# The first MLP matrix in seven block products too, 256 moving columns wide, and all of it ahead of the second matrix

## The chip, the cores and the metric

One NeuronCore of a Trainium2 chip runs the whole program. The metric is the device time of one execution in microseconds, from start to end. TensorE (PE) multiplies; VectorE (DVE), ScalarE (ACT) and GpSimd (POOL) do elementwise work; SyncE (SP) issues transfers.

## The reference, cut to what matters

One layer of a decoder trunk, in float32: 512 tokens, width 2048, MLP width 8192. A conformer convolution module is followed by a squared-ReLU MLP, both pre-normed and gated by a conditioning vector.

```python
h  = rms_norm(x1, norm2_g) * (1 + scale) + shift      # (512, 2048)
x2 = x1 + gate * (jnp.square(jax.nn.relu(h @ w1)) @ w2)   # w1 (2048, 8192), w2 (8192, 2048)
out = rms_norm(x2, final_g)
```

## The kernel before

Activations lie transposed: 128 features on the partitions, 512 tokens along a row. Every float32 operand is split into a rounded float32r part (`hi`) and a remainder (`lo`), and a product takes three matmuls: hi times hi, hi times lo, lo times hi. ACT writes the `hi` of a weight tile into `whi` with a copy, DVE the `lo` into `wlo` with a subtraction of two SBUF operands.

The work runs in stages: A (input matrix of the convolution), the convolution, B (its output matrix; its second half is called B1 in the code), C0 (the first 8 of the 64 hidden tiles of the MLP), and then the MLP loop. The 64 hidden tiles form 16 blocks of four (`SUB = 4`). The loop goes over `g` from 0 to 29, two `g` to a block.

- For `g >= 2`, `hidden_unit` multiplies two hidden tiles directly: per tile 16 contraction tiles times three matmuls of 512 columns, 48 matmuls. Over the loop that is 56 tiles.
- `products(g)` multiplies one block of hidden activations by half of the second matrix, as a 2x2 block product in seven products instead of eight (`PROD = 7`). Each product is 12 matmuls of 512 columns. Its right operand is a weight block or a sum of weight blocks; POOL makes the sums in place with `term` (four per `g`, 128x1024 each). Its left operand is a form of the activations (`form_part` on ACT, `form_rest` and `form_add` on DVE, kept in `dhi`, `dlo`). After each product, DVE adds the result from PSUM to totals in SBUF (`take`, 128x1024).
- Weight slots go through a ring of four (`RING = 4`): slot n+4 is split when TensorE has finished slot n. `slot_hi` is ACT's half, `slot_lo` DVE's. There are four slots for the two hidden tiles and seven for the products of a `g`.
- DVE also computes the gate of the residual with 64 multiply-and-reduce instructions (`gate`, 128x512).
- The last block of the second matrix is multiplied directly at the end, together with the totals; then come the last norm and the stores.

Each engine works through its own instructions in the order in which they are written. SP issues all transfers.

Of the kernel before, what the change touches and what calls it, by code (L numbers as in the profile page):

```python
# [13 lines left out]
P = 128  # L14
D = 2048
T = 512
# [31 lines left out]
PAIRS = 7  # L48
GATES = (2, 2, 2, 2, 2, 3, 3)
# [6 lines left out]
SLOTS_U = 2 * 2  # L56
LAST_PAIR = 2 * NSUB - 3
LAST_SLOTS = 2 * PROD + (LAST_PAIR - 1) * (SLOTS_U + PROD)
# [19 lines left out]
def trunk_kernel(nc, xT, c, w, ada, par, out):  # L78
# [3 lines left out]
    with ExitStack() as ctx:  # L82
# [21 lines left out]
        with ExitStack() as last:  # L104
            fhi = sb("fhi", [P, SUB * T], F32R, scope=last)
            flo = sb("flo", [P, SUB * T], F32R, scope=last)
        hhi = sb("hhi", [P, KC * T], F32R)
        xb = sb("xb", [P, KC * T])
# [3 lines left out]
        with ExitStack() as last:  # L112
            xf = sb("xf", [P, KC * T], scope=last)
# [15 lines left out]
        dhi = sb("dhi", [P, PROD * FORM], F32R)  # L129
        dlo = sb("dlo", [P, PROD * FORM], F32R)  # L130
        csq = sb("csq", [P, T])
        adaq = sb("adaq", [P, T])
# [14 lines left out]
        sums = (rstd[:], pr[:, COL["b_in"]:COL["b_in"] + FORM], csq[:])  # L147
# [68 lines left out]
        x1_parked, x1_back = sem("x1_parked"), sem("x1_back")  # L216
        u_in = [sem(f"u_in{i}") for i in range(2)]
        pset_in = [sem(f"pset_in{i}") for i in range(2)]
        s_hi, s_lo, s_mm = sem("s_hi"), sem("s_lo"), sem("s_mm")
        t_done = sem("t_done")  # L220
        first_relu, first_hidden, parked_relu = sem("first_relu"), sem("first_hidden"), sem("parked_relu")
        relu_done, hid_done = sem("relu_done"), sem("hid_done")
# [61 lines left out]
        def gate_at(g, i):  # L284

            x = g - 2
            return KC * (x // PAIRS) + sum(GATES[:x % PAIRS]) + i

        def gates_in(g):

            return GATES[(g - 2) % PAIRS]

# [10 lines left out]
        def half_at(g):  # L303

            return PROD * g if g < 2 else 2 * PROD + (SLOTS_U + PROD) * (g - 2)

        def unit_at(g, v, h):

            return half_at(g) + 2 * v + h

        def prod_at(g, i):

            return half_at(g) + (SLOTS_U if g >= 2 else 0) + i

# [4 lines left out]
        def set_slot(g):  # L319

            return 2 if g in (0, LAST_PAIR + 1) else 0

        def quarter(g, n):

            s = set_slot(g)
            pair = raw[:, s:s + 2, :].rearrange("p a (b c n) -> p (a b) c n", b=2, c=4)
            return pair[:, :, n, :]

        def quarter_tiles(g, n):

            return quarter(g, n).rearrange("p u (j n) -> p u j n", j=2)
# [5 lines left out]
        def form(buf, i, j=None, tt=None):  # L337

            if j is None:
                return buf[:, i * FORM:(i + 1) * FORM].rearrange("p (j t) -> p j t", j=2)  # L340
            return buf[:, bass.ds(i * FORM + j * (T // 2) + tt * P, P)]

        def corner_of(r, c):

            return hid[:, 2 * c * T:2 * (c + 1) * T].rearrange("p (j t) -> p j t", j=2)[:, :, r * T // 2:(r + 1) * T // 2]

        def total(p, n, lo=0, size=2 * T):

            return xb[:, bass.ds(p * KC * T // 2 + n * 2 * T + lo, size)]

        def sum_of(s, n):

            return sums[(0, 1, 0 if s else 2, 1 if s else 0)[n]].rearrange("p (j t) -> p j t", j=2)

        def parked(v):

            return xb[:, KC * T // 2 + v * T:KC * T // 2 + (v + 1) * T]

        OPERAND = (0, 3, 0, 3, 1, 2, 1)
        TERMS = (None, None, 1, 3, None, 2, 4)  # L360
        FORM_ORDER = ((0, 1, 2, 3, 4, 5, 6), (0, 2, 3, 1, 4, 5, 6))

        @block.sync
        def _(sp):
# [1475 lines left out]
```

## Time and profile before

| | |
|---|---|
| median of 3 runs | 1949.92 us (1949.31 to 1952.12) |
| the profiled execution, its own time | 1952.2 us |
| its span (first to last instruction) | 1950.1 us |
| PE busy | 1911.8 us, 98% |
| DVE busy | 1542.7 us, 79% |
| ACT busy | 819.8 us, 42% |
| POOL busy | 575.8 us, 30% |
| mean granted TensorE clock | 0.993 of 2.4 GHz |

Busy time counts an instruction from its start to its end. Matmuls overlap, so the rate of the TensorE is read from the distance between starts. A DVE or POOL instruction that is held up after its start shows as a long one, not as idle time.

### The profile page before, as it was taken

How to read it: one execution, taken by the hardware profiler on the slowest of the kernel's cores; microseconds unless marked ns; L12 is line 12 of the kernel's file. 1: busy time of each engine (PE TensorE's matmuls, PEld its weight loads, DVE VectorE, ACT ScalarE, POOL GpSimd, SP SyncE). 2: the span in 40 equal slices, each digit the busy share in tenths (PEclk: the TensorE clock that was granted, in tenths of full speed). 3: DMA queues.
4: the chain of work that ended last, by engine and by line, in shares of the span. 5: the costliest groups of instructions: out<-in, count | busy, mean ns of one | idle time of the engine just before them, and what ended most of it. 6: DMA issues, size and time to landing. Idle time of an engine off the chain costs nothing.

```text
span 1950.1 us, 22012 instructions
## 1 busy us (share of the span) xinstructions
PE 1911.8 (98%) x8432; PEld 1567.0 (80%) x8432; DVE 1542.7 (79%) x1677; ACT 819.8 (42%) x1011; POOL 575.8 (30%) x261
## 2 busy tenths in 40 slices
PE   7899999999999999999999999999999999999997
PEld 4678888878887878888888888888888888888886
DVE  7989999978898898768677686776867768677683
ACT  5455555553423344434334343343434434344343
POOL 0009999930000022322222222222222232222301
PEclk9999999999999999999999999999999999999998
DMA  9973222237797714222442224432244332342332
GB/s 389 401 273 109 100 94 95 99 149 292 299 408 281 295 67 172 102 97 102 150 151 100 98 98 147 145 114 97 98 139 146 109 108 97 135 152 103 109 130 86
DMA packets 83342, 308.87 MB, mean 158 GB/s; under 512 B 6705, under 2 KB 6961, under 8 KB 58673
## 3 DMA queue, kind: packets, MB, share of 16 engines
q1 hardware_dynamic: 83250, 307.64, 42.9%
q8 instruction: 57, 0.93, 0.2%
q14 instruction: 35, 0.29, 0.0%
HBM read 299.23 MB, written 8.39 MB: 158 GB/s over the span
## 4 chain that ended last, share of the span: by engine, by line
PE 84%; DVE 12%; issue 1%; ACT 1%; DMA 1%; SPq 1%; POOL 0%; POOLq 0%; DVEq 0%; ACTq 0%
PE ps L555 14%; PE ps L759 10%; PE ps L757 10%; PE ps L763 10%; PE ps L781 9%; PE ps L783 9%; PE ps L788 9%; PE ps L560 7%; DVE raw L1245 2%; DVE adar L1245 2%; DVE wlo L1267 2%; DVE ps L1341 1%; DMA raw<-w 1%; PE ps L821 1%; PE ps L822 1%
## 5 line engine op out<-in xcount | busy, mean ns | idle before, releaser
L1766 POOL TENSOR_TENSOR raw<-raw 128x1024 f32<-128x1024 f32 x116 | 315.3, 2718 | 1139.5 <-DVE wlo L1550 1136.1
L1550 DVE TENSOR_TENSOR wlo<-raw,whi 128x1024 fp32r<-128x1024 f32 x210 | 333.1, 1587 | 258.2 <-ACT whi L1108 258.0
L1108 ACT ACTIVATE whi<-raw 128x1024 fp32r<-128x1024 f32 x210 | 221.9, 1060 | 473.6 <-PE ps L763 327.7
L757 PE MATMUL ps<-hhi,whi 128*128 128x512 f32 x896 | 348.5, 389 | 0.0
L759 PE MATMUL ps<-hlo,whi 128*128 128x512 f32 x896 | 348.5, 389 | 0.0
L781 PE MATMUL ps<-whi,dhi 128*128 128x512 f32 x840 | 327.0, 389 | 1.5 <-DVE xb L1627 1.5
L783 PE MATMUL ps<-whi,dlo 128*128 128x512 f32 x840 | 326.8, 389 | 0.0
L555 PE MATMUL ps<-hlo,whi 128*128 128x512 f32 (+1 forms) x896 | 300.4, 390 | 7.1 <-DVE hlo L1251 7.1
L555 PE MATMUL ps<-hhi,whi 128*128 128x512 f32 (+1 forms) x896 | 301.2, 391 | 2.6 <-ACT hhi L1078 0.8
L1633 DVE TENSOR_TENSOR xb<-xb,ps 128x1024 f32<-128x1024 f32 x202 | 245.7, 1217 | 40.3 <-PE ps L788 40.3
L1341 DVE SCALAR_TENSOR_TENSOR ps<-xb,pr,ps 128x502 f32<-128x502 f32 (+22 forms) x358 | 230.8, 730 | 3.2 <-ACT ps L948 3.2
L788 PE MATMUL ps<-wlo,dhi 128*128 128x512 f32 x840 | 224.6, 389 | 1.2 <-DVE wlo L1550 1.2
L560 PE MATMUL ps<-hhi,wlo 128*128 128x512 f32 (+1 forms) x896 | 221.9, 389 | 1.2 <-DVE raw L1245 1.2
L763 PE MATMUL ps<-hhi,wlo 128*128 128x512 f32 x896 | 221.3, 389 | 0.0
L555 PEld LDWEIGHTS ps<-hlo,whi 128*128 128x128 f32 x896 | 167.7, 188 | 44.2 <-issue 7.1
L555 PEld LDWEIGHTS ps<-hhi,whi 128*128 128x128 f32 x896 | 167.5, 188 | 41.8 <-issue 4.3
L560 PEld LDWEIGHTS ps<-hhi,wlo 128*128 128x128 f32 x896 | 168.1, 188 | 36.5 <-issue 1.6
L759 PEld LDWEIGHTS ps<-hlo,whi 128*128 128x128 f32 x896 | 168.2, 188 | 35.0
L763 PEld LDWEIGHTS ps<-hhi,wlo 128*128 128x128 f32 x896 | 168.2, 188 | 34.9
L757 PEld LDWEIGHTS ps<-hhi,whi 128*128 128x128 f32 x896 | 168.1, 188 | 34.9
L1096 ACT ACTIVATE whi<-raw 128x1024 fp32r<-128x1024 f32 x112 | 118.6, 1061 | 176.3 <-PE ps L788 176.3
L781 PEld LDWEIGHTS ps<-whi,dhi 128*128 128x128 f32 x840 | 157.6, 188 | 35.4 <-issue 2.7
(192 smaller groups left out, 2122.1 us busy)
## 6 DMA issues: line engine op xcount, KB each, us to landing
raw<-w SPq DMA_DIRECT2D x112, 1024.0 KB, 6.7
raw<-w SPq DMA_DIRECT2D x128, 512.0 KB, 6.3
adar<-ada SPq DMA_DIRECT2D x36, 1024.0 KB, 7.4
raw<-ada SPq DMA_DIRECT2D x36, 1024.0 KB, 7.1
adaq<-ada SPq DMA_DIRECT2D x64, 256.0 KB, 3.3
xb<-xT SPq DMA_DIRECT2D x8, 1024.0 KB, 8.5
ada_h<-ada SPq DMA_DIRECT2D x4, 1024.0 KB, 17.9
ada_l<-ada SPq DMA_DIRECT2D x4, 1024.0 KB, 20.6
```

Of the source, the lines that this page charges most:

```text
L555: return pe.matmul(ps[:, bank, :], whi[:, slot, tile * P:(tile + 1) * P], x, start=first, stop=False, skip_group_check=True)
L560: return pe.matmul(ps[:, bank, :], wlo[:, slot, tile * P:(tile + 1) * P], x, start=False, stop=last, skip_group_check=True)
L757: pe.matmul(ps[:, bank, :], tile, ch(hhi, 8 * h + k), start=h == 0 and k == 0, stop=False, skip_group_check=True)
L759: pe.matmul(ps[:, bank, :], tile, ch(hlo, 8 * h + k), start=False, stop=False, skip_group_check=True)
L763: last = pe.matmul(ps[:, bank, :], ring(wlo, n)[:, k * P:(k + 1) * P], ch(hhi, 8 * h + k), start=False, stop=False, skip_group_check=True)
L781: pe.matmul(ps[:, bank + tt, :], form(dhi, i, j, tt), right, start=i < 4 and j == 0, stop=False, skip_group_check=True)
L783: pe.matmul(ps[:, bank + tt, :], form(dlo, i, j, tt), right, start=False, stop=False, skip_group_check=True)
L788: last = pe.matmul(ps[:, bank + tt, :], form(dhi, i, j, tt), ring(wlo, n)[:, j * T:(j + 1) * T], start=False, stop=False, skip_group_check ...
L1341: dve.scalar_tensor_tensor(out, ch(xb, c, 0, T - back), col("w_dw", c * TAPS + j), out, ALU.mult, ALU.add).then_inc(dv, 1)
L1550: dve.tensor_tensor(product_ring(wlo, n), quarter_tiles(g, OPERAND[i]), f(product_ring(whi, n)), ALU.subtract).then_inc(s_lo, 1)
L1633: dve.tensor_tensor(out, out, ps[:, bank:bank + 2, :], ALU.add).then_inc(evac, 1)
L1766: pool.tensor_tensor(quarter(g, out), quarter(g, of), quarter(g, by), ALU.subtract).then_inc(t_done, 1)
```

## The change

The MLP loop is taken apart. Blocks 0 and 1 of the hidden tiles come from C0 as before, block 2 by `direct_unit` (four tiles, 192 matmuls of 512 columns). The other 13 blocks, two hidden tiles at a time (26 sets `z`), are computed as 2x2 block products in seven products: the contraction is cut in two halves, the tokens in two halves of 256. `product1` is 24 matmuls with 256 moving columns. POOL makes four weight sums per set (`sum1`), and at the start four sums of activation blocks of 2048 elements (`t_sum`), which are split once into `t_upper`, `t_lower` and parts of `hhi`, `hlo`. The quarters of the result leave PSUM by small instructions of 256 columns: `leave` and `c21` on ACT, `c11`, `c12`, `c22` on DVE.

The forms of the activations for the second matrix (105 of 512 KB, hi and lo) are made in this stage into three staging buffers, and SP stores them to a DRAM tensor (`store_form`). When the whole first matrix is done, the second stage runs: `GROUPS = 8` groups, the first of one block, the others of two. `product2` accumulates both blocks of a group in PSUM, so that `take` comes once per product and group. POOL issues the loads of the forms back into the places of `hhi` and `hlo` (`load_sub` issues two transfers of 256 KB, hi and lo; a group of two blocks takes 14 calls, 28 transfers). The gate products run five to each half group of seven groups (`GATE_AT`). Before the MLP: the output of the second norm is written by ACT in full to `xb` and then copied to `hhi` (two instructions in place of one), and three of the four 1 MB stores that park `x1` in DRAM are issued in stage B1, where they were in C0.

```diff
-SLOTS_U = 2 * 2
-LAST_PAIR = 2 * NSUB - 3
+DIRECT = 2 * SUB
+FIRST_SET = 3
+SETS = 2 * (NSUB - FIRST_SET)
+GROUPS = NSUB // 2
+W2 = DIRECT + SETS * PROD
+LAST_SLOTS = W2 + (NSUB - 1) * 2 * PROD
+GATE_AT = (1, 3, 5, 7, 10)
...
+            for v in range(SUB):
+                direct_unit(v)
+            for z in range(SETS):
+                for x in range(PROD):
+                    product1(z, x)
+            for k in range(GROUPS):
+                for p in range(2):
+                    for i in range(PROD):
+                        for a in range(subs(k)):
+                            product2(k, p, i, a)
...
+            def product1(z, x):
+                n = slot1(z, x)
+                out = ps[:, bank1(z, (0, 2, 0, 2, 0, 1, 0)[x]), 0:HT]
...
+                for k in range(8):
+                    tile = ring(whi, n)[:, k * P:(k + 1) * P]
+                    hi, lo = act1(x, k)
+                    pe.matmul(out, tile, hi, start=fresh and k == 0, stop=False, skip_group_check=True)
+                    pe.matmul(out, tile, lo, start=False, stop=False, skip_group_check=True)
+                pe.wait_ge(s_lo, n + 1)
+                for k in range(8):
+                    last = pe.matmul(out, ring(wlo, n)[:, k * P:(k + 1) * P], act1(x, k)[0], start=False, stop=False,
+                                     skip_group_check=True)
+                last.then_inc(s_mm, 1)
...
+            for z in range(SETS):
+                b = z // 2 + 2
+                for x in range(PROD):
+                    if x == 4:
+                        c22(z)
+                    if x == (3 if z % 2 else 6):
+                        c12(z)
+                    if z % 2 and x == 1:
+                        c11(z - 1)
+                    if z % 2 and x == 5:
+                        c11(z)
+                    slot_lo(slot1(z, x) + RING)
...
+                    if z % 2 == 0:
+                        if x == 0:
+                            form_add(b, 1)
+                        if x == 3:
+                            form_add(b, 2)
+                        if x == 4:
+                            form_add(b, 3)
+                        if x in (1, 2, 3, 5, 6):
+                            form_rest(PROD * b + (1, 2, 3, 5, 6).index(x))
+                    elif x == 0:
+                        form_add(b, 4)
+                        form_rest(PROD * b + 5)
+                    elif x == 2:
+                        form_rest(PROD * b + 6)
...
+            for k in range(GROUPS):
+                for p in range(2):
+                    for j in range(subs(k) * PROD):
+                        i, a = j // subs(k), j % subs(k)
+                        if a == subs(k) - 1:
+                            take(k, p, i)
+                        slot_lo(slot2(k, p, i, a) + RING)
+                        if k and j in GATE_AT:
+                            gate_part(gate)
+                            gate += 1
...
+            def sum1(z, n):
+                out, of, by = (((1, 0), (1, 0), (1, 1)), ((0, 0), (1, 0), (0, 0)),
+                               ((1, 0), (0, 1), (0, 0)), ((0, 0), (1, 1), (0, 0)))[n - 1]
+                if n == 1:
+                    pool.wait_ge(row_in[z % 2 * 2 + 1], 16 * (z // 2 + 1))
+                else:
+                    pool.wait_ge(s_sum, 4 * z + n - 1)
+                    pool.wait_ge(s_lo, slot1(z, n - 2) + 1)
+                pool.tensor_tensor(block1(z, *out), block1(z, *of), block1(z, *by), ALU.add if n == 1 else ALU.subtract
+                                   ).then_inc(s_sum, 1)
...
+            def load_sub(b, i, a):
+                for buf, part in ((hhi, 0), (hlo, 1)):
+                    pool.dma_start(form_home(buf, i, a),
+                                 fd[b * PROD + i][:, part * FORM:(part + 1) * FORM].rearrange("p (j t) -> p j t", j=2)
+                                 ).then_inc(form_in[i], 16)
+            def load_form(k, i):
+                if k >= GROUPS:
+                    return
+                pool.wait_ge(s_mm, slot2(k - 1, 1, i, subs(k - 1) - 1) + 1)
+                for a in range(2):
+                    load_sub(2 * k - 1 + a, i, a)
...
+                    for n in range(1, 5):
+                        for a in range(subs(k)):
+                            term(set_of(k, p, a), n, k, p, a)
+                        if p == 0 and k and n == 2:
+                            load_form(k, 5)
+                        if p == 0 and k and n == 3:
+                            load_form(k, 6)
+                        if p == 1 and n == 3:
+                            load_form(k + 1, 0)
+                            load_form(k + 1, 1)
+                    if p == 1:
...
+                        for i in (2, 3, 4):
+                            load_form(k + 1, i)
```

## Rows read from the trace of the kernel before

**Rows 1.** The page, its head and part 1: busy us (share) xinstructions.

```profile
span 1950.1 us, 22012 instructions
PE 1911.8 (98%) x8432; PEld 1567.0 (80%) x8432; DVE 1542.7 (79%) x1677; ACT 819.8 (42%) x1011; POOL 575.8 (30%) x261
```

**Rows 2.** Stretches: PE, PEld, DVE, ACT, POOL busy us; clock; DMA share; GB/s.

```profile
530.00:590.00 60.00, 60.00 (x267) 49.69 (x266) 59.97 (x57) 14.89 (x13) 0.00 (x0) 1.00 1.00 405
675.00:716.00 41.00, 38.27 (x165) 30.46 (x165) 35.81 (x36) 20.81 (x30) 8.86 (x3) 1.00 0.17 67
716.00:1866.00 1150.00, 1150.00 (x5075) 952.21 (x5075) 849.50 (x796) 454.11 (x532) 306.39 (x113) 1.00 0.35 122
```

**Rows 3.** Timeline of PE, one product: start us, duration us, instruction.

```profile
999.85 0.39 PE L781 MATMUL ps<-whi,dhi 128*128 128x512 f32 x1
...
1002.57 0.39 PE L781 MATMUL ps<-whi,dhi 128*128 128x512 f32 x1
```

**Rows 4.** Narrow matmuls: timeline of PE, and line 721 with its durations.

```profile
1872.97 1.05 PE L833 MATMUL ps<-ident,xb 128*128 128x128 f32 x8
1873.78 0.48 PE L821 MATMUL ps<-fhi,whi 128*128 128x512 f32 x1
...
L721 PE MATMUL ps<-whi x11: 334/415/561, 413.7 to 415.9; 128*128 128x256 f32 x11
```

**Rows 5.** Timeline of DVE with POOL at rest.

```profile
1003.27 1.21 DVE L1633 TENSOR_TENSOR xb<-xb,ps 128x1024 f32<-128x1024 f32 x1
1004.40 1.21 DVE L1550 TENSOR_TENSOR wlo<-raw,whi 128x1024 fp32r<-128x1024 f32 x1
...
1007.80 0.68 DVE L1647 SCALAR_TENSOR_TENSOR adaq<-adaq,csq 128x512 f32<-128x512 f32 x1
...
1008.41 1.21 DVE L1633 TENSOR_TENSOR xb<-xb,ps 128x1024 f32<-128x1024 f32 x1
```

**Rows 6.** Four lines: durations ns, min/median/max.

```profile
L1550 DVE TENSOR_TENSOR wlo<-raw,whi x210: 1210/1226/3414, 676.4 to 1866.2; 128x1024 fp32r<-128x1024 f32 x105
...
L1556 DVE TENSOR_TENSOR wlo<-raw,whi x112: 1210/1225/1226, 726.7 to 1830.8; 128x1024 fp32r<-128x1024 f32 x112
...
L1633 DVE TENSOR_TENSOR xb<-xb,ps x202: 1205/1222/1222, 699.1 to 1874.7; 128x1024 f32<-128x1024 f32 x101
...
L1766 POOL TENSOR_TENSOR raw<-raw x116: 2369/2592/3282, 706.1 to 1861.6; 128x1024 f32<-128x1024 f32 x116
```

**Rows 7.** Timelines of POOL and DVE where they meet.

```profile
902.74 9.48 POOL L1766 TENSOR_TENSOR raw<-raw 128x1024 f32<-128x1024 f32 x3 [22.89 <-DVE wlo L1550]
918.25 2.40 POOL L1766 TENSOR_TENSOR raw<-raw 128x1024 f32<-128x1024 f32 x1 [6.03 <-DVE wlo L1550]
...
903.28 3.32 DVE L1550 TENSOR_TENSOR wlo<-raw,whi 128x1024 fp32r<-128x1024 f32 x1
908.74 1.22 DVE L1550 TENSOR_TENSOR wlo<-raw,whi 128x1024 fp32r<-128x1024 f32 x1 [2.14 <-ACT whi L1108]
909.89 2.88 DVE L1647 SCALAR_TENSOR_TENSOR adaq<-adaq,csq 128x512 f32<-128x512 f32 x1
...
918.45 1.22 DVE L1633 TENSOR_TENSOR xb<-xb,ps 128x1024 f32<-128x1024 f32 x1 [0.34 <-PE ps L788]
919.62 2.11 DVE L1550 TENSOR_TENSOR wlo<-raw,whi 128x1024 fp32r<-128x1024 f32 x1
```

**Rows 8.** Issue of a transfer by SP, the parking stores (KB, us to landing), a POOL group.

```profile
903.30 0.33 SPq L515 DMA_DIRECT2D adaq<-ada  x1
...
out<-xb SPq DMA_DIRECT2D x4, 1024.0 KB, 10.8
...
L1745 POOL TENSOR_TENSOR pacc<-pacc,quad 128x509 f32<-128x509 f32 x8 | 10.4, 1299 | 0.0
```

**Rows 9.** ACT copies: a weight slot; the second norm (min/median/max ns).

```profile
L1108 ACT ACTIVATE whi<-raw 128x1024 fp32r<-128x1024 f32 x210 | 221.9, 1060 | 473.6 <-PE ps L763 327.7
...
L1078 ACT ACTIVATE hhi<-quad,modb x8: 722/726/727, 597.9 to 669.4; 128x512 fp32r<-128x512 f32 x8
```

More of the change, by code:

```diff
@@ L718, in _ @@
             spread(2, 8)
-            pe.wait_ge(whi_done, B0 + 1)
-            for n in range(11):
-                pe.matmul(ps[:, 6, 0:T // 2], whi[:, 0, n * P:(n + 1) * P], whi[:, 0, 0:T // 2], start=True, stop=True,
-                          skip_group_check=True)
+            keep_busy(6, 6, B0 + 1)
             pe.wait_ge(rstd_done, 3)
@@ L1089, in _, with slot_hi @@
                         h2_hi(k)
[L1091 to L1103 removed]
+            def slot_hi(n):
+                if n >= LAST_SLOTS + BLK:
+                    return
@@ new lines, in relu, with squares, t_high @@
+            def relu(v, bank):
+                act.activation(ch(hid, v), ps[:, bank, :], ACT.Relu).then_inc(tile_relu, 1)
+            def squares(b):
+                for v in range(SUB):
+                    act.wait_ge(tile_relu, SUB * b + v + 1)
+                    act.activation(ch(hid, v), ch(hid, v), ACT.Square).then_inc(hid_done, 1)
+            def t_high(n):
+                src, out, _ = t_parts(n)
+                act.wait_ge(t_sum, (1, 3, 2, 4)[n - 1])
+                act.activation(out, src, ACT.Copy).then_inc(t_hi, 1)
@@ L1162, in _ @@
                 act.wait_ge(bank_done, 14 + v + 1)
[L1163 to L1169 removed]
+                relu(v, v)
+            squares(0)
             slot_hi(2)
[L1171 removed]
             slot_hi(3)
[L1173 to L1174 removed]
@@ new lines, in _ @@
+                relu(v, SUB + v)
+            squares(1)
+            slot_hi(7)
+            form_part(PROD)
+            form_part(PROD + 1)
+            slot_hi(8)
+            form_part(PROD + 2)
+            form_part(PROD + 3)
+            slot_hi(9)
+            for n in range(PROD + 4, 2 * PROD):
+                form_part(n)
+            slot_hi(10)
+            act.wait_ge(form_lo, 2 * PROD)
+            for v in range(SUB - 1):
+                act.wait_ge(s_mm, 2 * v + 2)
+                relu(v, v)
@@ L1617, in take @@
-            def take(g, i):
-                p, bank = g % 2, 2 * (i % 4)
-                dve.wait_ge(s_mm, prod_at(g, i) + 1)
+                out, hi = ring(wlo, n), f(ring(whi, n))
+                if n < DIRECT:
+                    src = raw[:, (2, 3, 0, 1)[n // 2], n % 2 * HALF:(n % 2 + 1) * HALF]
+                elif n < W2:
+                    src = block1((n - DIRECT) // PROD, *WEIGHT1[(n - DIRECT) % PROD])
+                elif n < LAST_SLOTS:
+                    k, p, i, a = where(n)
+                    src = quarter_tiles(set_of(k, p, a), OPERAND[i])
+                    out, hi = product_ring(wlo, n), f(product_ring(whi, n))
+                else:
+                    m = n - LAST_SLOTS
+                    src = set_area(4 * GROUPS - 2 + m // 4 * 2)[:, m % 4 * HALF:(m % 4 + 1) * HALF]
```

924 lines of the change are left out of this document (549 added, 375 removed).

## The prediction

> **What bounds the kernel now.** I read the page first, then the stretches, then the distance between matmul starts. PE is busy for 98% of the span [rows 1]. In the stretches the reader is to see that from 716 to 1866 us, the whole MLP loop but its start, PE is busy for every microsecond, at the full clock [rows 2]. What a matmul costs is the distance between starts: twelve of 512 columns take 1002.57 - 999.85 = 2.72 us, 226.7 ns each [rows 3]. The loop has 28 x 96 + 30 x 84 = 5208 of them: 1180.6 us. At its start PE idles another 2.7 us (41.0 less 38.3 [rows 2]). So TensorE bounds the loop, and each matmul less is worth its full price as long as nothing else takes its place.
>
> What could take its place shows only when durations are spread out. DVE's subtraction in `slot_lo` takes 1.22 us at the median and up to 3.4; the same operation in the slots of the hidden tiles (L1556), when POOL rests, never exceeds 1.23; `take`, with an operand in PSUM, never exceeds 1.22 [rows 6]. The timelines say why [rows 7]. A split that starts at 903.28, half a microsecond after a POOL sum, needs 3.32 us. One that starts at 919.62 ends at 921.73, 1.08 us after the POOL sum of 918.25 + 2.40; the `take` at 918.45, under that same sum, runs at full speed. It goes the other way too: the last of the three POOL sums could run only from the end of the split at 909.96, and took until 912.22, 2.26 us; the gate product behind it ended 0.55 us later. So a POOL sum and a DVE operation with two SBUF operands exclude each other, and take turns when both wait; a DVE operation with a PSUM operand runs beneath. I call this resource the shared side. Now it is used for some 53 of 82 us per block (eight POOL sums 18; 22 splits, eleven form operations and four or five gate products 35, by the prices below). The change loads it much more.
>
> **TensorE's part.** The change leaves 192 + 2520 = 2712 matmuls of 512 columns, 614.8 us, and 26 x 7 x 24 = 4368 of 256. The trace has eleven of 256, but at the lower clock (220 ns apart, 2.2 us for ten [rows 4]). A 512-column matmul costs 512/2.4 = 213.3 plus 13.4 ns; the same 13.4 on 106.7 gives 120 ns, which I take. Below, eight matmuls of 128 columns stand 101 ns apart [rows 4], so nothing per matmul costs more than that; as a lower bound 101, as an upper one 188, a whole weight load (PEld 952.21 us / 5075 [rows 2]) if loads didn't overlap each other, which the 101 speaks against. 4368 x 0.120 = 524.2. Sum 1139.0: 41.6 less than now.
>
> The Trainium skill (TensorE: Matmul & The Clock Gate, LDWEIGHTS) lets a weight load cost by its stationary columns, 107 ns for 128 of them; that would be hidden behind 120 as well, and agrees with the 101 of the row, but leaves only an eighth of the matmul's time to spare.
>
> **The stage of the first matrix, per two sets.** TensorE: 336 x 0.120 = 40.3 us. I lay DVE's and POOL's instructions out in their written order, each waiting for its turn. DVE, back to back, takes 1.13 us per 1024 elements and 0.61 per 512 [rows 5], 1.05 and 0.53 right behind a POOL sum [rows 7]; by these two points 256 elements cost 0.36. POOL takes 2.27 behind DVE, 2.40 alone. Fourteen splits 15.4, eleven form operations (seven remainders, four sums) 6.5, eight POOL sums 18.2, and of the six corner additions, which run beneath POOL, half uncovered 1.1: 41.2 us. So the shared side, not TensorE, sets 41.2 per pair of sets (40.1 with all additions covered, 42.3 with none). The ring lets TensorE run three slots ahead, over 8 us, more than the swings of some 6 us between iterations, so the averages count. Thirteen pairs: 13 x 0.9 = +12 us over TensorE's part. ACT has 14 splits at 1.06 [rows 9] and small work, under 30 of 41.
>
> **The stage of the second matrix.** In a group of one block, 7 splits 7.7, 4 POOL sums 9.1, and 4 of 7 `take` uncovered 4.5 make 21.3 against TensorE's 19.0; twice, +5. In each of the 14 other half groups TensorE needs 168 x 0.2267 = 38.1. Fourteen splits 15.3, five gate products 2.9, eight POOL sums 18.2 make 36.4 for the shared side alone. Seven `take` at 1.13 come on top, unless POOL holds the side just then. In the written order (gate after j = 1, 3, 5, 7, 10; POOL's sums released by the splits of products 0, 1 and 4) four of seven fall beneath a POOL sum and three don't: 3.4, in all 39.8 (36.4 with all covered, so that TensorE would set 38.1; 44.3 with none). 14 x 1.7 = +24.
>
> **POOL as a DMA queue.** In a group of two blocks POOL issues 28 loads, eight in the first half and 20 in the second. No row shows a DMA issued by POOL. Behind `load_form` in the queue stand the sums: load 5 stands ahead of the third pair of sums, which ACT and DVE need for product 3; loads 2 to 4 stand ahead of the next group's first sums, needed for product 2. At SP's 0.33 us per issue [rows 8] both hide (under 1.4 us per four loads the third pair isn't late). At 1.3 us, a POOL instruction of 512 elements [rows 8], the next group's sums start 10 us late and a group loses about 8. Between them I take 0.8 us: some 2.3 us lost per group, 7 x 2.3 = +16, with 0 and +55 as ends.
>
> The Trainium skill (DMA: Bandwidth & Descriptors, SWDGE vs HWDGE vs iDMA) says that GpSimd writes its descriptors into SBUF, on state from which VectorE can lock it out. No run here shows it; by it each issue could wait for a DVE operation, half of 1.1 us on average, an estimate of 15 us of POOL's time per group, and that speaks for the upper end.
>
> **Seams.** Where the first stage begins, ACT has behind slot 11 two activation copies of 2048 elements (about 2 us each by its 1.06 per 1024), a relu and four squares before `leave`; product 2 waits for it: +3. Where the second stage begins, POOL may start its sums only after the last form load, and product 3 needs the third of them: +4. The 2.7 us at the loop's old start go. Net +4. Ahead of the MLP, the second norm's first copy becomes two (0.7 us more before the first matmul [rows 9]). The three stores of 1 MB, now in B1, come where DMA share is 1.00 at 405 GB/s and DVE is busy 59.97 of 60 us [rows 2], 2.6 us of transfer each; PE is full there too, so only part comes through: +2. The first POOL sum of 2048 elements (4.6) blocks DVE's splits in C0: +1. Together +4 (0 to 8).
>
> **The sum.** -41.6 + 12 + 5 + 24 + 16 + 4 + 4 = +23.4. The profiled execution took 1952.2 us, so 1975.6; it lies 2.3 above the median of the runs shown, so 1973.3. I predict 1973 us, 1.2% slower. Less than 0.2%, 3.9 us, can't be told from no change here.
>
> **The rivals.**
> - **TensorE stays the bound, faster.** Place: the half groups. If DVE, ahead of TensorE, waits for matmuls where POOL sums then fit, and the issues hide, only the seams stay: -41.6 + 8 = about -33, 1917 us; with the additions of the first stage partly uncovered, 1925. It decides once a half group, issues included, takes under 39.3: then the excess (12 + 5 + 14 x 1.2) is under 33.6. For it: 39.8 is near 38.1, and the 36.4 allows it. Against: in steady state the slower one always waits, so DVE arrives late and finds no free time. Chance 0.26.
> - **The shared side binds, the issues are free.** 1973 - 16 = 1957; and with one more `take` covered, about 1948, no change. I give the neighbourhood within 0.2% 0.08.
> - **POOL's queue binds.** With 1.3 us per issue or more, +23.4 - 16 + 55 = +62, 2012; around it 1995 to 2040. For it: the second half's 20 issues and 8 sums, 26 + 18 = 44 us, exceed 38.1. Chance 0.16.
> - **Narrow matmuls pay for their weights.** At 188 ns, 4368 x 0.068 = +297, less the 12 that this hides: about 2258. At 130 ns, +32. Against it stands the 101. Chance 0.04.
> - The forecast, 1954 to 1995, has 0.46.
>
> **How the numbers follow.** Faster 0.26; same 0.08; slower 0.46 + 0.16 + 0.04 = 0.66. The range 1918 to 2008 leaves out the narrow-matmul case, half of the queue case and a quarter of the first rival: 0.19. Cases of both signs hold much of it; the likeliest one's own range is 1954 to 1995.
>
> **What would show it.** Right: 256-column matmuls 120 ns apart inside a product; waits of PE for `wlo` and `whi` in both stages, with PE's rate below full; splits with medians well above 1.22 us; a pair of sets in 41 to 42 us, a half group in 40 to 42. Wrong: stretches of the second stage with PE busy throughout (38.1 per half group), or starts 188 apart, or long idle times of ACT before POOL's sums with POOL between transfers (its queue). B1 and C0 a few us longer, or not.

## The result, and the profile after

The changed kernel takes 2035.58 us (median of 4 runs, 2033.3 to 2037.68); the kernel before, run beside it, 1949.62 (1949.26 to 1952.12). The ratio is 1.0438, interval 1.042 to 1.0456: 4.4% slower. The forecast was 1973 with a range that ended at 2008, so the direction was right and the size was not, by 62 us.

The page of the changed kernel, head and part 1, against [rows 1]:

```profile
span 2034.7 us, 26683 instructions
PE 1913.7 (94%) x10299; PEld 1636.9 (80%) x10299; DVE 1805.5 (89%) x1731; ACT 932.9 (46%) x1204; POOL 1062.9 (52%) x583
```

PE is as busy as before in microseconds, though its part was to fall by 41.6, and waits for 6% of the span. The stretches say where (columns as in [rows 2]): two ahead of the MLP and one in C0, then the whole stage of the first matrix, then that of the second:

```profile
530.00:590.00 60.00, 60.00 (x266) 49.71 (x265) 57.74 (x54) 14.89 (x13) 0.00 (x0) 1.00 1.00 407
590.00:610.00 20.00, 14.69 (x58) 12.00 (x57) 12.18 (x18) 6.71 (x9) 0.00 (x0) 0.74 0.70 295
640.00:660.00 20.00, 17.20 (x70) 13.67 (x69) 18.51 (x16) 5.52 (x6) 5.96 (x1) 0.91 0.72 274
...
742.20:1300.30 558.10, 531.42 (x4369) 527.86 (x4368) 496.50 (x408) 324.18 (x473) 288.26 (x114) 0.99 0.53 188
1300.30:1956.30 656.00, 603.02 (x2522) 480.17 (x2521) 609.04 (x454) 227.11 (x226) 484.12 (x319) 0.97 0.71 208
```

Before, PE waited in the loop only at its start [rows 2]. Now the second stage has PE busy for 603 of 656 us and DVE for 609. With the first starts of PE's lines as boundaries, the 84.6 us between the two profiled spans are made up so:

| stretch | before | changed | difference |
|---|---|---|---|
| to the end of C0 | 685.9 | 698.7 | +12.8 |
| first matrix's rest and second matrix | 1184.3 | 43.5 + 558.1 + 656.0 | +73.3 |
| last block, norm, stores | 79.9 | 78.4 | -1.5 |

TensorE's own price of the narrow matmuls, as a timeline of PE at the end of one product and the start of the next:

```profile
934.98 0.28 PE L952 MATMUL ps<-hlo,whi 128*128 128x256 f32 x1
935.10 0.28 PE L951 MATMUL ps<-hhi,whi 128*128 128x256 f32 x1
935.22 0.28 PE L952 MATMUL ps<-hlo,whi 128*128 128x256 f32 x1
935.34 1.12 PE L955 MATMUL ps<-hhi,wlo 128*128 128x256 f32 x8
938.15 0.36 PE L951 MATMUL ps<-hlo,whi 128*128 128x256 f32 x1 [1.69 <-DVE quad L1853]
938.34 0.28 PE L952 MATMUL ps<-t_lower,whi 128*128 128x256 f32 x1
```

Starts are 120 ns apart, as forecast. The reader also sees the wait of the first stage: in 12 of the 13 even sets the seventh product stands idle 1.7 us for `c22` (L1853) and starts 1.85 us late. Such a set takes 22.2 us where an odd one takes 20.2.

### The profile page after: what moved, and what is told of

Same layout as the page of the kernel before. It is cut to its first block, busy times and chain, and to the rows that moved or that the text cites. A ratio compares the mean times of both kernels' runs of the same rounds, so it can differ in the third digit from the quotient of the medians.

```text
span 2034.7 us, 26683 instructions
## 1 busy us (share of the span) xinstructions
PE 1913.7 (94%) x10299; PEld 1636.9 (80%) x10299; DVE 1805.5 (89%) x1731; ACT 932.9 (46%) x1204; POOL 1062.9 (52%) x583
## 4 chain that ended last, share of the span: by engine, by line
DVE 30%; issue 15%; DMA 7%; POOL 7%; PE 5%; ACT 4%; SPq 1%; DVEq 0%; POOLq 0%; ACTq 0%
DVE wlo L1806 17%; DMA pr<-ada 7%; POOL raw L2106 4%; DVE pr L1974 3%; DVE xb L1959 2%; ACT whi L1328 2%; POOL raw L2092 2%; DVE wide L1834 2%; SPq L588 1%; PE ps L1019 1%; PE ps L1020 1%; PE ps L1024 1%; PE ps L1031 1%; DVE adar L1509 1%; DVE raw L1509 1%
## 5 line engine op out<-in xcount | busy, mean ns | idle before, releaser
L1806 DVE TENSOR_TENSOR wlo<-raw,whi 128x1024 fp32r<-128x1024 f32 x306 | 562.9, 1847 | 73.8 <-ACT whi L1328 72.5
L983 PE MATMUL ps<-whi,hhi 128*128 128x512 f32 x840 | 336.5, 401 | 31.8 <-ACT whi L1328 28.8
L985 PE MATMUL ps<-whi,hlo 128*128 128x512 f32 x840 | 333.7, 397 | 0.0
L990 PE MATMUL ps<-wlo,hhi 128*128 128x512 f32 x840 | 233.7, 401 | 21.2 <-DVE wlo L1806 21.0
L983 PEld LDWEIGHTS ps<-whi,hhi 128*128 128x128 f32 x840 | 161.6, 192 | 74.5 <-ACT whi L1328 37.9
L952 PE MATMUL ps<-t_lower,whi 128*128 128x256 f32 x832 | 205.3, 284 | 0.0
L715 PEld LDWEIGHTS ps<-hhi,whi 128*128 128x128 f32 x896 | 167.7, 188 | 46.6 <-issue 9.0
L951 PE MATMUL ps<-hhi,whi 128*128 128x256 f32 x832 | 205.1, 284 | 0.0
L715 PEld LDWEIGHTS ps<-hlo,whi 128*128 128x128 f32 x896 | 168.4, 188 | 44.7 <-issue 7.1
L720 PEld LDWEIGHTS ps<-hhi,wlo 128*128 128x128 f32 x896 | 168.1, 188 | 36.5 <-issue 1.7
L985 PEld LDWEIGHTS ps<-whi,hlo 128*128 128x128 f32 x840 | 161.9, 193 | 33.9
```

The costliest lines, as they stand in the source:

```text
L715: return pe.matmul(ps[:, bank, :], whi[:, slot, tile * P:(tile + 1) * P], x, start=first, stop=False, skip_group_check=True)
L720: return pe.matmul(ps[:, bank, :], wlo[:, slot, tile * P:(tile + 1) * P], x, start=False, stop=last, skip_group_check=True)
L951: pe.matmul(out, tile, hi, start=fresh and k == 0, stop=False, skip_group_check=True)
L952: pe.matmul(out, tile, lo, start=False, stop=False, skip_group_check=True)
L983: pe.matmul(ps[:, bank + tt, :], form(hhi, i, a, j, tt), right, start=i < 4 and a == 0 and j == 0, stop=False, skip_group_check=True)
L985: pe.matmul(ps[:, bank + tt, :], form(hlo, i, a, j, tt), right, start=False, stop=False, skip_group_check=True)
```

## Where the work waits in the changed kernel

The groups and waits that matter (groups: busy us, mean ns, idle before and releaser; waits: us, times, longest):

```profile
L1806 DVE TENSOR_TENSOR wlo<-raw,whi 128x1024 fp32r<-128x1024 f32 x306 | 562.9, 1847 | 73.8 <-ACT whi L1328 72.5
...
L2092 POOL TENSOR_TENSOR raw<-raw 128x1024 f32<-128x1024 f32 x104 | 287.8, 2777 | 293.9 <-DVE wlo L1806 284.1 <-DMA raw<-w 9.8
...
L2106 POOL TENSOR_TENSOR raw<-raw 128x1024 f32<-128x1024 f32 x64 | 189.2, 2974 | 93.8 <-DVE wlo L1806 93.5
...
L1974 DVE SCALAR_TENSOR_TENSOR pr<-pr,rstd 128x512 f32<-128x512 f32 x64 | 106.0, 1656 | 31.5 <-DMA pr<-ada 31.4
...
L2111 POOL DMA_DIRECT2D hhi<-forms x105 | 78.4, 747 | 7.1 <-PE ps L955 7.0
```

```profile
ACT whi L1328 <- POOL raw L2106: 131.8, 32, 8.9
ACT whi L1328 <- POOL wide L2106: 130.9, 30, 10.8
...
DVE pr L1974 <- DMA pr<-ada: 31.4, 27, 2.9
...
PE ps L951 <- DVE quad L1853: 20.8, 13, 1.7
```

DVE's split, 1.22 us undisturbed [rows 6], means 1.85; the gate product, 0.68 undisturbed [rows 5], means 1.66. A form load costs POOL 0.747 us to issue. In the second stage ACT, whose high part comes ahead of every split, waits 263 us for POOL's sums.

How two averages that fit can still make a wait shows around 920 us in the first stage. Timelines of DVE, ACT and POOL:

```profile
918.36 4.71 DVE L1806 TENSOR_TENSOR wlo<-raw,whi 128x1024 fp32r<-128x1024 f32 x2
926.52 2.27 DVE L1806 TENSOR_TENSOR wlo<-raw,whi 128x1024 fp32r<-128x1024 f32 x1 [3.45 <-ACT whi L1328]
...
925.42 1.06 ACT L1328 ACTIVATE whi<-raw 128x1024 fp32r<-128x1024 f32 x1 [1.64 <-POOL raw L2092]
...
918.25 2.41 POOL L2092 TENSOR_TENSOR raw<-raw 128x1024 f32<-128x1024 f32 x1 [1.23 <-DVE wlo L1806]
921.88 5.82 POOL L2092 TENSOR_TENSOR raw<-raw 128x1024 f32<-128x1024 f32 x2 [1.23 <-DVE wlo L1806]
```

A split frees a tile; POOL's sum writes it; ACT makes the high part of the sum; only then can DVE split it. DVE stands idle for 3.45 us in that chain, while it is late for everything behind. Over the eight pairs of sets from 918.9 to 1257.9 us DVE is busy for 303.5 us of recorded time (37.9 a pair of 42.4), so it is idle for 4.4 us a pair while PE waits behind it; 3.6 of the 4.4 go to waits for ACT's high part.

The worst place of the second stage comes once in six of the seven groups of two blocks. Timelines of DVE, PE, POOL and SP:

```profile
1538.07 6.68 DVE L1974 SCALAR_TENSOR_TENSOR pr<-pr,rstd 128x512 f32<-128x512 f32 x1 [0.32 <-DMA pr<-ada]
...
1537.80 1.21 PE L990 MATMUL ps<-wlo,hhi 128*128 128x512 f32 x4
1543.08 0.80 PE L983 MATMUL ps<-whi,hhi 128*128 128x512 f32 x1 [4.07 <-ACT whi L1328]
1543.67 0.63 PE L985 MATMUL ps<-whi,hlo 128*128 128x512 f32 x1
1544.10 0.63 PE L983 MATMUL ps<-whi,hhi 128*128 128x512 f32 x1
...
1529.94 6.72 POOL L2106 TENSOR_TENSOR wide<-wide 128x1024 f32<-128x1024 f32 x2
1536.61 0.74 POOL L2111 DMA_DIRECT2D hhi<-forms  x1
...
1539.50 4.69 POOL L2106 TENSOR_TENSOR wide<-wide 128x1024 f32<-128x1024 f32 x2
...
1517.91 9.61 SPq L588 DMA_DIRECT2D raw<-w  x8
1527.56 1.28 SPq L669 DMA_DIRECT2D pr<-ada  x1
```

Four form loads (2.9 us) stand ahead of the third pair of sums in POOL's queue. The gate product, whose load SP could issue only behind eight set loads, starts at 1538.07 and does not get through until both sums are done. TensorE stands idle 4.07 us for the high part and then runs its next matmuls 427 ns apart instead of 227. The granted clock of the stretch behind the wait is 0.50, the lower of its two levels, 1.2 GHz:

```profile
1543.00:1548.00 5.00, 4.92 (x12) 3.86 (x13) 5.00 (x5) 2.98 (x4) 4.01 (x5) 0.50 0.49 116
```

From start to start, less the 227 ns of a matmul, the wait is 4.2 us. Six such waits of 4.2 us and one of 5.3 stand in the second stage, and 74 matmul starts there follow the last by 380 to 470 ns, some 200 ns more than they need: 15 us.

## The experiments

All medians stand beside the kernel before on the same chip (1950.7 to 1951.4 us). Stage times are taken from each profile like those above.

**Ahead of the MLP.** Parks 0 and 1 ahead of B1's loads, park 2 behind them, POOL's first operand sum later:

```diff
+            park(0)
+            park(1)
             for j in range(8):
...
-                if j in (1, 2, 5):
-                    park((1, 2, 5).index(j))
...
-                if j == 1:
-                    park(3)
+                if j < 2:
+                    park(2 + j)
...
-                    pool.wait_ge(hlo_done, 2 * KC + (KC // 2 if n == 0 else KC))
+                    pool.wait_ge(hlo_done, 3 * KC)
```

> Two edits ahead of the MLP: the first two parks of x1 are issued before B1's loads (their data is there at 509 us, and the DMA share of 520:530 is 0.33) and the third goes behind B1's loads; POOL's first operand sum waits for all of hlo. Theory (the parks compete with B1's loads, and POOL's sum of 649.6 us holds DVE for 5.6 us, both with a fall of the granted clock behind the gap): C0 ends near 690 instead of 698.7 (7 to 11 us earlier), the clock of 580:600 and of 640:660 is 1.00 or close, total 2027 (2022 to 2031). Rival (the start is late for the longer code of B1's last gap, or the operand sums moved to 686 us hold up the direct stage instead): C0 ends at 694 or later, or the direct stage grows by what is won; total 2033 or more.

Measured 2029.0 (ratio to before 1.0392, 1.0375 to 1.041). C0 ends at 688.1, 10.6 us earlier. The same stretches of this run, against 14.69 us of PE at clock 0.74 and 17.20 at 0.91:

```profile
590.00:610.00 20.00, 18.35 (x84) 14.52 (x84) 15.55 (x20) 6.71 (x9) 0.00 (x0) 0.91 0.50 201
640.00:660.00 20.00, 20.00 (x90) 16.55 (x89) 17.07 (x20) 9.05 (x10) 0.00 (x0) 1.00 0.70 275
```

But with the later operand sums the first set takes 33.5 us instead of 29.4, so the total falls only by 6.6. The theory holds for its stretch, and its total was met. The rival had the operand sums hold up the direct stage; that stayed at 43.5, and the delay came one stage later.

**Order of the first stage.** In even sets the second form sum and its part behind `c22`:

```diff
-                        if x == 3:
+                        if x == 4:
                             form_add(b, 2)
-                        if x == 4:
+                        if x == 5:
                             form_add(b, 3)
-                        if x in (1, 2, 3, 5, 6):
+                        if x in (1, 2, 4, 5, 6):
```

> In the even sets the second form sum and its form part move from product 3 to product 4, the third sum to product 5; so DVE comes to c22 straight from the slot's low part. Theory (TensorE waits 1.9 us ahead of product 6 of each even set only because DVE is behind these two at c22, with one product of slack): the wait goes, a pair of sets takes 40.4 to 40.8 us instead of 42.4, the stage 535 instead of 558, total 2011 (2007 to 2016). Rival (the shared side of DVE and POOL, forecast at 41.2 us a pair, binds on the average): the wait reappears at another place and a pair takes 41.2 or more; total 2020 to 2035.

Measured 2030.06 (1.041, 1.0392 to 1.0427). The wait for `c22` in even sets is gone, and waits come back at the fifth product of even sets and the seventh of odd ones:

```profile
PE ps L951 <- ACT wide L1407: 9.2, 13, 3.6
PE ps L951 <- DVE quad L1853: 7.7, 11, 0.7
```

The first of these lines includes one wait of 3.6 us in the first set. A pair still takes 42.2 us, against 42.4. Of the 5.7 us that the stage wins, 3.9 are in the first set (25.5 instead of 29.4). My theory fell: the place of the wait was an accident of the order, and the pace of the pair did not hang on it.

**Gate loads.** First the loads left out, then the loads sent elsewhere, then another place:

```diff
-                sp.dma_start(adaq, ada[:, M_G2 + n % KC, n // KC * T:(n // KC + 1) * T]).then_inc(adaq_in, 16)
...
+                dve.wait_ge(gate_used, n)
-                dve.wait_ge(adaq_in, 16 * (n + 1))
+                dve.wait_ge(adaq_in, 16)
```

> The 63 loads of gate weights behind the first are left out (the gate products go on over the same buffer, so the gate values are not those of the reference); SP issues none of them and DVE waits for none. Theory (the gate load stands behind eight set loads in SP's order and lands when DVE needs it, 31 us of DVE's wait in 27 places): half groups 41.5 instead of 43.4 on average, the second-matrix stage 630 instead of 656, total 2010 (2000 to 2018). Rival (DVE is bound by the shared side there, so that a wait which goes is only filled by POOL's sums): at most 6 us, total 2029 or more.

Measured 2010.7 (1.0305, 1.0288 to 1.0322); second stage 631.4.

```diff
-                sp.dma_start(adaq, ada[:, M_G2 + n % KC, n // KC * T:(n // KC + 1) * T]).then_inc(adaq_in, 16)
+                sp.dma_start(aside[n], ada[:, M_G2 + n % KC, n // KC * T:(n // KC + 1) * T]).then_inc(aside_in, 16)
...
```

> The gate loads stay, same size, same waits and same place in SP's order, but 63 of the 64 go to a scratch tensor in DRAM; DVE goes on over the first load's data and waits for none (so the gate values are not those of the reference). Theory (it is DVE's wait for the landing in the one buffer that costs the 25 us that the run without the loads won): total 2008 to 2015. Rival (SP's issue slots and the traffic cost it): total 2028 or more.

Measured 2010.17 (1.03, 1.0284 to 1.0316); second stage 631.6. In both, DVE waits for no gate load. The two agree to half a microsecond, so neither SP's issues nor the transfers cost anything. DVE's wait for the landing in the one buffer is the 25 us.

```diff
-GATE_AT = (1, 3, 5, 7, 10)
+GATE_AT = (0, 2, 4, 6, 8)
```

> Gate products at slots 0, 2, 4, 6, 8 of a half group instead of 1, 3, 5, 7, 10, so that SP issues each gate load ahead of the eight set loads and not behind them. The run without the gate loads won 24.8 us, all in the second stage. Theory (their place in SP's queue is what costs): most of it comes back here with the loads kept, second stage 632 to 640 instead of 656, total 2012 to 2020. Rival (the load's traffic or the one buffer costs, wherever it stands): total 2027 or more.

Measured 2037.22 (1.0439, 1.0423 to 1.0455): nothing won. The products of 7 us are gone (the longest takes 2.90), but their median is 1.21 instead of 0.69, since more of them meet a sum, and DVE waits 35.5 us for the loads instead of 31.4. Placement alone does not give DVE time that it lacks. Two buffers were not tried, for want of space.

**Form loads issued by ScalarE.**

```diff
-                    pool.dma_start(form_home(buf, i, a),
+                    act.dma_start(form_home(buf, i, a).bitcast(F32),
...
                         slot_hi(n + RING)
+                        if p == 1 and j % subs(k) == subs(k) - 1:
+                            load_form(k + 1, j // subs(k))
```

> The 210 form loads of the second-matrix stage are issued by ScalarE behind its high parts (same tiles, same order) instead of by POOL; POOL keeps only its sums there. Theory of the shared side (DVE is held by POOL's sums whenever they run; POOL's issues, 0.75 us each, cost only because they push its sums back): little changes while the sums stay, -3 to -12 us in the second stage (POOL is free 10.8 of 43.5 us a half group already), total 2023 to 2033. Rival (POOL's queue binds, 9.4 us of issues and 22.9 us of sums in a half group, with ACT's high parts waiting for the sums, 132 us + 131 us): half groups fall to 40 us, total 1990 or less.

Measured 1997.78 (1.0242, 1.0226 to 1.0258): 38 us won where I had expected 2 to 12; the rival was nearer. The second stage takes 620.0. Its first half groups fall from 24.6 and 22.9 us to 19.1 and 20.6. The longest gate product is 2.88, TensorE's longest wait there is 2.35 instead of 5.3, and only 13 starts stand at the lower level instead of 74. POOL has 10 us free in a half group of the changed kernel, and its issues cost all the same: they stand just ahead of sums that ACT waits for. The edit also moves some issues to other moments, and no run parts that from the change of engine.

**POOL's sums cut short** to 32 of 1024 elements (both stages then multiply wrong operands):

```diff
+                out, of, by = (block1(z, *v)[:, 0:32] for v in (out, of, by))
...
+                out, of, by = (quarter(z, v)[:, :, 0:8] for v in (out, of, by))
```

> POOL's sums of both MLP stages are cut to 32 of their 1024 elements (the block products then use wrong operands; all orders and waits stay). Theory (the shared side of DVE and POOL is the price of both stages): even and odd sets at 20.16 us each, so the first-matrix stage 531 instead of 558; half groups 39 to 40 instead of 43.4, the second stage 600 to 610 instead of 656; total 1955 to 1970. Rival (the wait for c22, the gate loads and POOL's form loads are costs of their own order): the wait of 1.9 us in even sets stays and half groups stay above 42; total 2010 or more.

Measured 1918.22 (0.9829, 0.9813 to 0.9846), below the expected 1955. Windows of the two stages:

```profile
741.80:1268.80 527.00, 524.79 (x4370) 524.31 (x4369) 340.77 (x404) 320.87 (x468) 44.73 (x111) 1.00 0.56 198
1268.80:1840.10 571.30, 571.30 (x2523) 473.05 (x2522) 424.36 (x456) 232.38 (x226) 180.25 (x319) 1.00 0.81 242
```

The second stage is 2520 matmuls at 226.7 ns, 571.3 us, without one wait, and a pair of sets takes 40.3, with gate loads, form loads and `c22` as they were. So each of those costs only as long as DVE's time is short, and here POOL's sums make it short: with the sums cut, no gate product takes over 0.70 us and the median split is back at 1.22. The cut takes away three things at once: the holding of DVE, POOL's own time in the chain from split to split, and the form loads' wait behind the sums. No run parts them.

**The sums on DVE.** The same sums at full size (104 in the first stage and, by the trace, 120 in the second), each behind the low part that frees its tile; POOL keeps the form loads:

```diff
...
+            def slot_lo(n):
+
+                slot_low(n)
+                if n == DIRECT - 1:
+                    sum1(0, 1)
+                elif DIRECT <= n < W2:
+                    z, x = (n - DIRECT) // PROD, (n - DIRECT) % PROD
+                    if x < 3:
+                        sum1(z, x + 2)
+                    elif x == 6 and z < SETS - 1:
+                        sum1(z + 1, 1)
+                elif W2 <= n < LAST_SLOTS:
+                    k, p, i, a = where(n)
+                    for m, aa in TERM_AT1[i] if k == 0 else TERM_AT2[i, a] if (i, a) in TERM_AT2 else ():
+                        term(k, p, m, aa)
...
```

> All 104 + 112 block sums of the two MLP stages move from POOL to DVE, each placed behind the low part that frees its tile; POOL only issues the form loads. Theory (a POOL sum of 1024 elements shuts DVE out of its SBUF operands for 2.3 us where DVE makes the same sum in 1.13): DVE per pair of sets 26.0 + 8 x 1.2 = 35.6 us, under TensorE's 40.4, so the first-matrix stage takes 527 to 531; DVE per half group 28.3 + 7.5 x 1.2 = 37.3 us of TensorE's 38.1, with the gate loads' wait left, so the second stage 575 to 600 instead of 656; total 1920 to 1950. Rival (DVE has no room for the sums, its order puts them ahead of low parts that TensorE waits for): stages of 545 and 630 or more, total 1990 or more.

Measured 1941.5 (0.9953, 0.9938 to 0.9968): 94 us less than the changed kernel, and faster than the kernel before. The two stages, as windows:

```profile
741.70:1284.70 543.00, 529.92 (x4369) 527.47 (x4368) 456.59 (x511) 323.93 (x475) 8.30 (x12) 0.99 0.53 194
1284.70:1860.10 575.40, 573.05 (x2523) 472.52 (x2522) 547.54 (x572) 229.37 (x223) 142.61 (x199) 1.00 0.81 238
```

The second stage takes 575.4, as expected. The first takes 543.0, more than the 531 expected: its first set takes 27.6, and the wait for `c22` is down to 0.9 us, not gone. DVE, with the sums on top of its own work, is busy for 548 us of the second stage, where in the changed kernel it is busy for 609 without them.

**The start of the first stage.**

```diff
-            t_high(3)
-            t_high(4)
             act.wait_ge(s_mm, DIRECT)
             relu(SUB - 1, SUB - 1)
-            squares(2)
...
                     slot_hi(slot1(z, x) + RING)
+                    if z == 0 and x == 0:
+                        t_high(3)
+                        squares(2)
+                    if z == 0 and x == 2:
+                        t_high(4)
...
```

> Start of the first-matrix stage alone: ScalarE copies the first product out of its bank ahead of the high parts of operands 3 and 4 and of the squares of the third block, and these follow behind the next slot and the one after. Theory (TensorE's 6.1 us ahead of the third product wait only for that copy): the first set takes 23 to 24.5 us instead of 29.4, total 2029 to 2031, since the later sets keep their 42.4 a pair. Rival (DVE's low part of the operand is late as well, so that the wait moves to the fifth product): total 2033 or more.

Measured 2033.33 (1.0426, 1.041 to 1.0442): too little to call a gain. In its profile the wait ahead of the third product is gone, but the one ahead of the seventh grows to 4.7 us; the first set takes 27.8. The rival was right in the total, and in that the wait moves; it named the fifth product.

**Together**, with gate products at even slots, then with them back and the order of the form sums changed as well:

> Together: the block sums and the four operand sums ahead of them on DVE, parks 0 and 1 ahead of B1's loads and park 2 behind them, gate products at even slots, and at the start of the first-matrix stage the copy of the first product ahead of two operand parts. Theory: 10.6 us before the MLP as in the run with the parks moved, the wait of 6 us at the third product gone, stages of 525 and 572 to 580, total 1895 to 1915, under the kernel before by 2 to 3%. Rival (DVE's bunched work leaves waits of its own at the start and in the first group of the second stage): 1920 to 1945.

Measured 1935.68 (0.9918, 0.9903 to 0.9933). C0 ends at 687.8, but the stages take 542.7 and 581.9, the second 6.5 more than with the sums on DVE alone and the old places of the gate products. The theory (1895 to 1915) missed; the total lies in the rival's range, but the first group of the second stage, which the rival named, has no wait. The time lies in the first set (26.6), in 0.9 us at the seventh product of each even set, and in later half groups.

> The combination before with the gate products back at their first places and with the order of the form sums in even sets as in the run that moved them behind c22. Theory (with DVE at 35.6 us of work in a pair of 40.4 the wait ahead of the seventh product does not come back at another place, as it did while POOL held DVE): pairs of 40.4, first-matrix stage 528 to 533 instead of 542.7, second 575 to 578 instead of 581.9, total 1912 to 1922. Rival (DVE's order binds by bunches, and the wait moves to other products as before): 1928 or more.

Measured 1914.98 (0.982, 0.9806 to 0.9835): 1.8% faster than the kernel before. Its page, head and part 1, then the two stages:

```profile
span 1913.2 us, 26682 instructions
...
PE 1871.4 (98%) x10299; PEld 1620.8 (85%) x10299; DVE 1696.5 (89%) x1959; ACT 933.9 (49%) x1204; POOL 411.3 (21%) x355
```

```profile
731.50:1258.00 526.50, 524.68 (x4369) 524.28 (x4368) 456.19 (x510) 320.90 (x474) 8.28 (x12) 1.00 0.56 199
1258.00:1834.60 576.60, 573.16 (x2523) 472.64 (x2523) 547.51 (x572) 229.43 (x223) 142.59 (x199) 1.00 0.81 238
```

and three of its groups:

```profile
L1811 DVE TENSOR_TENSOR wlo<-raw,whi 128x1024 fp32r<-128x1024 f32 x306 | 373.4, 1221 | 61.4 <-ACT whi L1331 59.5
...
L1822 DVE TENSOR_TENSOR raw<-raw 128x1024 f32<-128x1024 f32 x104 | 127.3, 1224 | 8.5 <-DVE wlo L1811 0.5
...
L2033 DVE SCALAR_TENSOR_TENSOR pr<-pr,rstd 128x512 f32<-128x512 f32 x64 | 44.1, 689 | 23.6 <-DMA pr<-ada 23.5
```

DVE does 228 instructions more than in the changed kernel and is busy for 109 us less: the split is back at 1.22 us, the gate product at 0.69. From the third set on every set takes 20.2 us, which is TensorE's price. DVE still waits 23.5 us for gate loads, and most of that costs nothing now. Not all: three of TensorE's four waits above 0.3 us in the second stage, 0.8 to 1.3 us each, come right behind such a wait of DVE. Timelines of DVE and PE:

```profile
1466.14 0.69 DVE L2033 SCALAR_TENSOR_TENSOR pr<-pr,rstd 128x512 f32<-128x512 f32 x1 [2.69 <-DMA pr<-ada]
...
1468.03 1.20 PE L993 MATMUL ps<-wlo,hhi 128*128 128x512 f32 x4 [1.26 <-DVE wlo L1811]
```

The order of the form sums, worth 0.2 us in a pair as long as POOL held DVE, is worth 0.9 us a pair here.

**The kernel before with its sums on DVE:**

```diff
+                    if 0 < g <= LAST_PAIR and i in (0, 1, 4):
+                        for m in {0: (1, 2), 1: (3,), 4: (4,)}[i]:
+                            term(g, m)
...
```

> The kernel before with its 116 block sums on DVE instead of POOL, each behind the low part that frees its tile. Theory (there TensorE is busy 98% of the span and DVE 79%, so the sums' place has little to give; the gain of 94 us in the changed kernel is the repair of what the change itself brought in): 1948 to 1952. Rival (sums on POOL hold back this kernel as well, and the move is worth as much without the change): 1940 or less.

Measured 1953.73 (11 runs; 1.0011, 1.0002 to 1.002): no gain, if anything 0.1% lost. So the 1.8% is not something the kernel before could have had by that move. With the sums on POOL the change costs 4.4%; with the sums on DVE and the repairs of order it brings 1.8%.

## Why the prediction was wrong, step by step

Of the 62 us by which the forecast was low, the second stage holds about 36, the first about 19 and the stretch ahead of the MLP about 9; the rest makes up for about 1.

- **What bounds the kernel, and TensorE's part** were right: 120 ns a narrow matmul, 1139.0 us in all, 41.6 less. The last combination has these times in its stages but for 8 us.
- **The shared side** was the right mechanism. Cutting the sums short gave both stages back to TensorE, and moving them to DVE nearly did. How much of it is the holding of DVE and how much POOL's own time in the chain stays open. A DVE sum takes the side for 1.13 us where a POOL sum takes it for 2.27 and more. The prices that I had derived were enough to see this repair, and I did not look for it. The Trainium skill (Perfetto Trace Analysis, Optimizing Scalar/DVE Operations) says that, with a port shared, moving work between these two engines might not help; here the move from GpSimd onto the busier VectorE won 94 us in the changed kernel, and nothing in the kernel before. The other direction was not run.
- **First stage, 41.2 us a pair, +12: it was 42.4, +27.** The step that failed is "the ring lets TensorE run three slots ahead, so the averages count". The sum counted only how long the side is used. The chain from split to sum to high part to the next split leaves DVE idle for most of those 4.4 us a pair, and an average of uses has no term for it. Nor do TensorE's waits go by the ring alone: the seventh product waits for `c22`, which must read the fifth, so one product of 2.9 us is the slack there, not three. The experiment on the order showed that with the sums on POOL this slack only says where the wait appears. That the chain is what binds is read from the trace (3.6 of the 4.4 us are waits for ACT's high part, which often waits for POOL's sum); no run changed the chain alone.
- **Second stage, +29 and the queue's +16: together +85.** The first group took 47.5 us (42.6 forecast), the other half groups 45.8 and 41.1 in turn. Three things were mis-sized or missing. The issue was priced right, 0.8 against 0.75 us, but "2.3 us lost per group" was not: six groups lost 4.2 us each in one wait, and then 1.6 to 2.8 us more at TensorE's lower level. The run with the issues on ScalarE gives 36 us for all of this in the stage. The gate products stood in the sum as 2.9 us of DVE's work; their loads, from one buffer and behind eight set loads, stood nowhere, and were worth 25 us by two runs. With DVE as full as here, most of its wait is a loss: without the 31.4 us of waiting for gate loads the stage is 24.6 shorter. The 36, the 25 and the 81 us of moving the sums don't add up: they are the same shortage, relieved at different ends.
- **Seams, +4:** what the second seam cost is in the 85. In the first, the copy ahead of the third product came as named, but the first set took 7 us more than a later even one, not 3. Removing that one wait moved it (run on the start of the stage).
- **Ahead of the MLP, +4 (0 to 8): it was +12.8.** I put the parks at +2, because TensorE was full in the stretch where they are issued. The stretch itself stayed full (60.00 of 60); the bill came behind it, where the `ada` loads that they had delayed hold the second norm, and behind a gap of 5.0 us from start to start at 591.6 the clock is 0.74 in the stretch from 590 to 610. POOL's sum in C0, put at +1, was a gap of 3.2 us at 649.6 and seven matmuls at the lower level. The run with both moved gave back 10.6 us.
- **The rivals.** "TensorE stays the bound" was wrong for this order of work and right for the last combination. That this took 1915 where the rival said 1917 is partly chance: the 1917 holds 8 us of seams alone, and the combination has its 8 us in its stages. "POOL's queue binds" named 2012 and the place, at a price per issue of 1.3 that was not the real one; its range reached 2040 and would have held the result. I had given it 0.16 because I priced issues alone. The 1948 for one more addition covered is a slip: 14 x 1.13 = 16 us from 1957 make 1941; nothing else rests on it. Narrow matmuls did not pay for their weights.
- **The Trainium skill** (DMA: Bandwidth & Descriptors, SWDGE vs HWDGE vs iDMA) has VectorE, in its 2-port performance mode, locking GpSimd out of the SBUF state that it writes descriptors into. The forecast left that condition out, and no run shows whether a VectorE operation here is in that mode. The traces show no such wait: the 193 issues that lie for the most part under a VectorE operation take 0.746 us in the mean, the 17 others 0.742, and the longest 0.90. The 15 us a group that I had worked out from the page did not come. What stands ahead of the sums is the issues' own time, 2.9 us for four.

## What to carry to other kernels

When two engines exclude each other, first ask which of them does the shared job in less time: an operation moved to the busier engine can free it. Before a sum of averages is believed, follow one item through its whole chain of engines, and count the idle time of the shared one in it; once that engine is full, the order of its work and the small slack of one buffer decide as well. And a wait of four microseconds on TensorE can cost more than itself.

## What the runs showed of the hardware

- **A DVE product held from before the sum.** Once in each of six groups of the changed kernel the gate product starts while POOL issues form loads, 0.5 to 1.8 us ahead of POOL's next sum by the records, and ends only 0.56 us behind both sums, after 5.7 to 7.1 us. Of the 112 DVE operations that start under such an issue in the second stage, 104 run undisturbed; the eight others are these six and two splits of 2.5 and 4.2 us. In the last combination, where no sum follows on POOL, all 121 run undisturbed. Why these few don't slip in ahead is open; POOL's recorded starts may be late.
- **TensorE's level falls behind a longer wait and not behind a short one, and between them it can go either way.** In the changed kernel's second stage 6 to 12 matmuls stand 427 ns apart behind each of the six waits of 4.2 us, six behind the one of 5.3 and seven behind one of 2.35. Behind the twelve waits of 1.85 us in the first stage there are none. In the run without the gate loads, three of the seven waits of 2.3 us have six or seven such matmuls behind them, and four have none.
- **A 256 KB load issued by POOL** takes 0.74 to 0.75 us of its queue. By SP it takes 0.33 [rows 8], and 1.28 once behind eight issues of 512 KB, which took 9.61 us in a row where the median of such an issue is 0.62. What holds SP there no run shows.
